# Short and long convolution of a Hyena block in one stage, with the value computed first and the table loaded in quarters

**Profiler page.** One profiled execution on the slowest core, in us unless ns is written; L12 is line 12 of the kernel. 1 busy time (PEld: TensorE's weight loads), 2 busy tenths in 40 slices (PEclk: granted clock), 3 DMA queues, 4 the chain that ended last, 5 costly groups with the idle time before them and its releaser, 6 DMA issues.

```text
span 2555.0 us, 37446 instructions; the slowest of 8 cores (2526.6 to 2555.0 us)
## 1 busy us (share of the span) xinstructions
PE 2075.9 (81%) x12368; PEld 1047.9 (41%) x12368; DVE 1021.1 (40%) x1689; ACT 936.0 (37%) x1496; POOL 765.4 (30%) x762
## 2 busy tenths in 40 slices
PE   4594658787757788999999797878477799999999
PEld 1232244444344433444444264444244344444444
DVE  4734153535545833213031524445476551312213
ACT  2241367878411026120203648687301054021120
POOL 0252406060034512342614042320154305143240
PEclk8697878888878899999999898989788899999999
DMA  9696725041253560745450044130553420322313
GB/s 223 90 213 155 173 51 126 33 121 38 39 171 107 169 91 9 99 67 75 68 73 1 1 105 99 57 91 15 136 182 94 116 34 8 59 33 34 50 17 132
DMA packets 204305, 220.91 MB, mean 86 GB/s; under 512 B 11670, under 2 KB 161463, under 8 KB 202679
## 3 DMA queue, kind: packets, MB, share of 16 engines
q0 software_dynamic: 105056, 75.32, 21.5%
q1 hardware_dynamic: 99064, 143.21, 17.5%
HBM read 251.85 MB, written 41.94 MB: 115 GB/s over the span
## 4 chain that ended last, share of the span: by engine, by line
PE 68%; ACT 8%; issue 8%; DVE 6%; DMA 5%; SPq 3%; POOL 1%; POOLq 1%; ACTq 0%; DVEq 0%
PE ps L1542 17%; PE ps L1527 16%; PE ps L813 5%; PE ps L1158 3%; PE ps L1514 3%; PE ps L387 3%; PE ps L1274 3%; SPq L211 2%; PE ps L828 2%; PE ps L1305 2%; PE ps L969 2%; ACT hT L664 2%; PE ps L954 2%; ACT PTc L1037 2%; ACT PT L1044 2%
## 5 line engine op out<-in xcount | busy, mean ns | idle before, releaser
L1527 PE MATMUL ps<-hT,wr 128*128 128x512 bf16 x2048 | 449.7, 382 | 17.6 <-ACT rl L1570 17.6
L1598 DVE SCALAR_TENSOR_TENSOR xT<-ps,modv,xT 128x512 f32<-128x512 f32 x256 | 192.1, 751 | 668.6 <-PE ps L1542 668.6
L1542 PE MATMUL ps<-yT,wr 128*128 128x512 bf16 x2048 | 445.3, 379 | 0.0
L1570 ACT ACTIVATE rl<-ps 128x512 bf16<-128x512 f32 x256 | 152.4, 597 | 612.8 <-PE ps L1527 602.3
L1636 POOL TENSOR_TENSOR yT<-rl 128x512 bf16<-128x512 bf16 x256 | 265.1, 1038 | 327.4 <-ACT rl L1570 327.2
L1527 PEld LDWEIGHTS ps<-hT,wr 128*128 128x128 bf16 x2048 | 200.3, 98 | 260.5 <-issue 24.9
L1542 PEld LDWEIGHTS ps<-yT,wr 128*128 128x128 bf16 x2048 | 199.4, 98 | 238.9
L1068 DVE TENSOR_TENSOR PT<-PT,ebt 128x576 bf16<-128x576 bf16 (+7 forms) x256 | 112.4, 448 | 133.9 <-ACT PT L1044 131.9
L1044 ACT ACTIVATE PT<-ps 128x576 bf16<-128x576 f32 (+7 forms) x256 | 157.8, 639 | 9.2 <-PE ps L969 6.3
L969 PE MATMUL ps<-yT,KTz 128*128 128x512 bf16 (+1 forms) x448 | 120.1, 348 | 46.4 <-ACT PT L1044 45.4
L813 PE MATMUL ps<-hT,wnext 128*128 128x512 bf16 x512 | 126.3, 391 | 6.7 <-ACTq L223 4.6
(11 more groups left out here) (166 smaller groups left out, 2914.9 us busy)
## 6 DMA issues: line engine op xcount, KB each, us to landing
fr<-fwdE SPq DMA_DIRECT2D x64, 256.0 KB, 4.6
kb<-khat SPq DMA_DIRECT2D x64, 256.0 KB, 3.9
fr<-invE SPq DMA_DIRECT2D x64, 256.0 KB, 4.2
wr<-w_up POOLq DMA_DIRECT2D x16, 1024.0 KB, 10.5
wr<-w_down POOLq DMA_DIRECT2D x16, 1024.0 KB, 8.8
ebt<-biasbank SPq DMA_DIRECT2D x16, 960.0 KB, 4.7
slab<-w_mod POOLq DMA_DIRECT2D x24, 512.0 KB, 10.3
oddt<-oddt SPq DMA_DIRECT2D x24, 512.0 KB, 8.8
```

What stands on the lines that cost most here:

```text
L1527: m = pe.matmul(BANK[n % 4], lhsT=ring[r % 4][:, k, (fc % 4) * 128:(fc % 4 + 1) * 128], rhs=hT[:, k, blk(b)], start=(k == 0), stop=(k == 7))
L1542: m = pe.matmul(BANK[n % 4], lhsT=ring[r % 4][:, fc, (dc % 4) * 128:(dc % 4 + 1) * 128], rhs=actT[:, fc, blk(b)], start=(fc == 0), stop=(f ...
L1570: act.activation(out=rl[n % 2][:, :], in_=BANK[n % 4], func=AF.Relu).then_inc(*sig("rl", l, fg, n))
L1598: dve.scalar_tensor_tensor(out=xT[:, dc, blk(b)], in0=BANK[n % 4], scalar=modv[:, l, 40 + dc:41 + dc], in1=xT[:, dc, blk(b)], op0=ALU.mult ...
```

**Starting point.**

| what | before |
|---|---|
| time, median of 3 runs (lowest to highest) | 2559.0 us (2555.96 to 2563.93) |
| profiled execution: its time / span of its slowest core | 2556.6 / 2555.0 us |
| spans of the eight cores | 2526.6 to 2555.0 us |
| mean granted TensorE clock of the cores | 0.902 to 0.912 |
| busy share: PE / DVE / ACT / POOL | 81% / 40% / 37% / 30% |
| chain that ended last: PE / ACT / issue / DVE / DMA / SP's queue | 68% / 8% / 8% / 6% / 5% / 3% |
| L1158, matmuls of the short convolution | 88.2 us busy, 384 of them |
| L1274, forward transform | 80.2 us busy for 512, 35.0 us idle before them, 32.0 of it for the tile `fr` |
| L1291, even inverse | 74.8 us busy for 256, 62.1 us idle before them, 48.8 of it for the tile `fr` |

**Reference program.**

```python
def short_conv(u, w, b):                      # width 3, centred, along the sequence
    ...
    for j in range(HY_SHORT):
        y = y + up[:, j:j + L] * w[j]
    return y

def hyena_mixer(u, ...):
    u = short_conv(u, conv_w, conv_b)
    x1, x2, v = jnp.split(u, 3, axis=-1)
    k = hyena_filters(L, f1_w, f1_b, f1_freq, f2_w, f2_b, f2_freq, f3_w)
    z = v.astype(jnp.float32)
    for o, gate in enumerate((x1, x2)):
        conv = two_sided_fft_conv(z, k[:, 0, o], k[:, 1, o])
        z = gate.astype(jnp.float32) * (conv + hy_bias[o].astype(jnp.float32) * z)
    return z.astype(u.dtype)

def trunk_layer(x, ...):
    ...
    u = h @ w_in
    ...
    y = jnp.concatenate([y_pool, y_hy, y_na], axis=-1) @ w_out
    x = x + gate1 * y
    ...
```

**Modification.** The stage boundary between the short and the long convolution is removed. The chunks of the short convolution are taken in the order value, first gate, second gate (`FCS`), and the transposes of the value for order 0 stand among the matmuls of the last eight steps. Four of the five ring tiles get addresses that the short convolution doesn't use, and are loaded while it runs; the fifth, and the first spectrum, wait for its last VectorE operation. The odd table is loaded in quarters: the first as soon as `hT` has been read, then the first two spectra, the second quarter, and the last two behind tile 6. Further spectra are requested one block later than before in relation to the tiles. TensorE does the even part of block 1 ahead of the odd part of block 0, and begins two of the four odd inverses ahead of the last two even ones. The second part of `w_out` has an address of its own and is loaded from the end of the last even inverse.

```diff
-    def load_odd(tab, key):
-        for q in range(4):
+    def load_odd(tab, key, quarters=range(4)):
+        for q in quarters:
...
+        FCS = (4, 5, 0, 1, 2, 3)
+        NKB, NF = 3, 5
+        ring = [A.s(f"fr{i}", [128, 1024], BF16) for i in range(NF - 1)]
...
         def pe_short():
             for n in range(24):
-                fc, b = n // 4, n % 4
+                x, b = n // 4, n % 4
+                fc = FCS[x]
...
+                if 16 <= n < 24:
+                    pe_transposes(0, (n - 16) // 4, n % 4)
 
         def act_short():
...
+                if n >= 17:
+                    act_zt(0, (n - 17) // 4, (n - 17) % 4)
+            act_zt(0, 1, 3)
...
-        sp.wait_ge(*at("hymm", l, 23))
-        load_odd(oddt, ("hy", l))
...
-        end_stage()
...
+            def inverse_odd(o, n, j0, j1):
...
+                elif n == 2 + o:
+                    pe.wait_ge(*at("om", l, o, 6))
...
+                for j in range(j0, j1):
+                    for ri in range(2):
+                        m = pe.matmul(INV[1][n], lhsT=Y1[:, ri * 8 + j, cc * 128:(cc + 1) * 128],
+                                      rhs=oddt[:, ri, j, tb * 512:(tb + 1) * 512], start=(j == 0 and ri == 0),
+                                      stop=(j == 7 and ri == 1))
...
                 forward(o, 0, 0)
-                for g in range(4):
-                    transposes(o, 1, g)
+                forward(o, 1, 0)
+                if o == 1:
+                    for g in range(4):
+                        pe_transposes(1, 1, g)
                 forward(o, 0, 1)
-                for j in range(1, 8):
+                forward(o, 1, 1)
+                for j in range(2, 8):
                     forward(o, j, 0)
                     forward(o, j, 1)
-                    if j >= 2:
-                        inverse_even(o, j - 2)
+                    inverse_even(o, j - 2)
+                inverse_odd(o, 0, 0, 5)
+                inverse_odd(o, 2 + o, 0, 5)
                 inverse_even(o, 6)
                 inverse_even(o, 7)
-                inverse_odd(o)
+                inverse_odd(o, 0, 5, 8)
+                inverse_odd(o, 1, 0, 8)
+                inverse_odd(o, 2, 0 if o else 5, 8)
+                inverse_odd(o, 3, 5 if o else 0, 8)
...
+                if o == 0:
+                    act.wait_ge(*at("hyu", l, 5))
...
+            def tile(t):
+                kind, o, j, ri = tiles[t]
                 if t >= NF:
                     pk, po, pj, pri = tiles[t - NF]
                     sp.wait_ge(*at("fmm" if pk == "f" else "ie", l, po, pj, pri))
...
+                elif t == NF - 1:
+                    sp.wait_ge(*at("hyu", l, 5))
+                sp_dma(ring[t % NF][:, :], (fwdE_d if kind == "f" else invE_d)[ri * 8 + j], f"fr{t % NF}", l, t)
+
+            def spectrum(k_):
+                n, m_ = divmod(k_, 2)
+                if k_ >= NKB:
+                    pn, pm = divmod(k_ - NKB, 2)
+                    sp.wait_ge(*at("prod", l, *divmod(pn, 8), 1 + 2 * pm))
+                elif k_ == 0:
+                    sp.wait_ge(*at("hyu", l, 5))
+                sp_dma(kb[k_ % NKB][:, :], khat[l, n // 8, n % 8, m_], f"kb{k_ % NKB}", l, n // 8, 2 * (n % 8) + m_)
+
+            for t in range(NF - 1):
+                tile(t)
+            sp.wait_ge(*at("hymm", l, 23))
+            load_odd(oddt, ("hy", l), (0,))
+            spectrum(0)
+            spectrum(1)
+            load_odd(oddt, ("hy", l), (1,))
+            for t in range(NF - 1, len(tiles)):
+                tile(t)
+                if t == 6:
+                    load_odd(oddt, ("hy", l), (2, 3))
+                kind, o, j, ri = tiles[t]
+                if kind == "f" and j >= (1 if o else 2):
+                    spectrum((o * 8 + j - 1) * 2 + ri)
+                elif kind == "i" and j == 5:
+                    spectrum((o * 8 + 7) * 2 + ri)
...
+        wo2 = A.at("wo2", [128, 2, D], BF16, TOP)
+        pool.wait_ge(*at("ie", l, 1, 7, 1))
+        pool.dma_start(out=wo2[:, :, :], in_=rows(w_out[l], 768, 1024, 0, D)).then_inc(*dsig("wo2", l))
         end_stage()
...
-            pool.dma_start(out=wo2[:, :, :], in_=rows(w_out[l], 768, 1024, 0, D)).then_inc(*dsig("wo2", l))
```

More of the change, by code:

```diff
@@ L1147, in hyena_phase @@
         acc = [A.s(f"acc{i}", [128, NT], F32) for i in range(2)]
+        TOP = A.mark()
         dsts = [x1T, x1T, x2T, x2T, vT, vT]
+        FCS = (4, 5, 0, 1, 2, 3)
+        NKB, NF = 3, 5
+        ring = [A.s(f"fr{i}", [128, 1024], BF16) for i in range(NF - 1)]
+        uv3 = A.s("uv3", [128, 256], F32)
+        A.reset(mark)
+        Y0 = A.s("Y0", [128, 3, 2, 256], BF16)
+        Y1 = A.s("Y1", [128, 16, 256], BF16)
+        Pt, T0, S0 = (A.s(n, [128, 512], F32) for n in ("Pt", "T0", "S0"))
@@ new lines, in hyena_phase, with pe_transposes @@
+        Om = [A.s(f"om{i}", [128, 512], F32) for i in range(2)]
+        UV = [A.s(f"uv{i}", [128, 256], F32) for i in range(3)] + [uv3]
+        kb = [A.s(f"kb{i}", [128, 512], F32) for i in range(NKB)]
+        ring.append(A.s("fr4", [128, 1024], BF16))
+        assert A.mark() <= TOP, (A.mark() - TOP, A.TOP - STAGE)
+        zt = A.at("zt", [128, 2, 8, 256], BF16, YT_OFF + 2 * 4096)
+        G = [Pt, T0, S0, Om[0]]
+        def pe_transposes(o, par, g):
+            n = (o * 2 + par) * 4 + g
+            if o == 1 and g == 0:
+                pe.wait_ge(*at("gated_v", l, 0, par, 3))
+                pe.wait_ge(*at("gated_p", l, 0, par, 2))
+                if par == 0:
+                    pe.wait_ge(*at("gst", l, 0, 1, 0))
+                    pe.wait_ge(*at("gst", l, 0, 0, 3))
+            elif o == 0 and g == 0 and par == 0:
+                pe.wait_ge(*at("hyu", l, 1))
+            if n >= 2:
+                po, pr, pg = (n - 2) // 8, ((n - 2) // 4) % 2, (n - 2) % 4
+                pe.wait_ge(*at("zt", l, po, pr, pg))
+            for tl in range(2):
+                for c in range(2):
+                    a = ((g * 2 + tl) * 128) * 2
+                    src = vT[:, c, a:a + 256].rearrange("p (t two) -> p t two", two=2)[:, :, par]
+                    m = pe.transpose(out=TR[o][n % 2][:, (tl * 2 + c) * 128:(tl * 2 + c + 1) * 128], in_=src,
+                                     identity=identb[:, :])
+            m.then_inc(*sig("ztr", l, o, par, g))
@@ new lines, in act_zt @@
+        def act_zt(o, par, g):
+            n = (o * 2 + par) * 4 + g
+            act.wait_ge(*at("ztr", l, o, par, g))
+            if o == 1 and g == 0:
+                act.wait_ge(*at("fmm", l, 0, 7, 1))
+                act.wait_ge(*at("omm", l, 0, 7))
+            act.copy(out=zt[:, par, g * 2:g * 2 + 2, :],
+                     in_=TR[o][n % 2][:, 0:512].rearrange("p (t c) -> p t c", t=2)).then_inc(*sig("zt", l, o, par, g))
+        TR = [[psT, BANK[5].bitcast(BF16)], [psT, BANK[3].bitcast(BF16)]]
@@ L1160, in pe_short @@
                 m.then_inc(*sig("hymm", l, n))
+                if 16 <= n < 24:
+                    pe_transposes(0, (n - 16) // 4, n % 4)
         def act_short():
             for n in range(24):
-                fc, b = n // 4, n % 4
+                x, b = n // 4, n % 4
+                fc = FCS[x]
                 act.wait_ge(*at("hymm", l, n))
[L1166 to L1169, removed]
+                if b == 0 and x >= 2:
+                    act.wait_ge(*at("hyu", l, x - 2))
+                act.copy(out=ust[x % 2][:, blk(b)], in_=BANK[n % 4])
+                act.activation(out=acc[x % 2][:, blk(b)], in_=BANK[n % 4], func=AF.Identity,
                                scale=sm(lo + C_CW + 6 + fc), bias=sm(lo + C_CB + fc)).then_inc(*sig("acc", l, n))
+                if n >= 17:
+                    act_zt(0, (n - 17) // 4, (n - 17) % 4)
+            act_zt(0, 1, 3)
         def dve_short():
-            for fc in range(6):
-                u, a, dst = ust[fc % 2], acc[fc % 2], dsts[fc]
-                dve.wait_ge(*at("acc", l, fc * 4 + 3))
+            for x in range(6):
+                fc = FCS[x]
+                u, a, dst = ust[x % 2], acc[x % 2], dsts[fc]
+                dve.wait_ge(*at("acc", l, x * 4 + 3))
                 dve.scalar_tensor_tensor(out=a[:, 1:NT], in0=u[:, 0:NT - 1], scalar=sm(lo + C_CW + fc), in1=a[:, 1:NT],
-                                         op0=ALU.mult, op1=ALU.add).then_inc(*sig("tapm", l, fc))
-                dve.wait_ge(*at("tapm", l, fc))
+                                         op0=ALU.mult, op1=ALU.add).then_inc(*sig("tapm", l, x))
+                dve.wait_ge(*at("tapm", l, x))
                 a_hi = a[:, 256:NT].rearrange("p (s t) -> p s t", t=256)[:, :, 0:1]
@@ L1185, in dve_short @@
                 dve.scalar_tensor_tensor(out=a_lo, in0=u_hi, scalar=nw[:, l, 6 + fc:7 + fc], in1=a_lo, op0=ALU.mult,
-                                         op1=ALU.add).then_inc(*sig("edge", l, fc))
-                dve.wait_ge(*at("edge", l, fc))
+                                         op1=ALU.add).then_inc(*sig("edge", l, x))
```

(69 more changed lines are left out.)

**Effect.** Run time went down by 2.9%.

The changed kernel takes 2483.4 us against 2557.5 us, a ratio of 0.9707 (95% interval 0.9686 to 0.9728): 74 us less. All ratios here, and the times in this text, are of executions in which no die ran at a lower clock than the other.

A forecast was written before the change was run, and what follows sets the result against it. The prediction saw no engine full, the loop held by turns through the transfer queue, and VectorE setting the pace after. Start 45, loop 20, odd inverse 14, w_out 13, less 4 for transposes: 88 us off 2559, so 2471, range 2445 to 2502.

The forecast's parts named there:

- the wait for `w_out`: End of both layers: the 6.9 us wait for the output weights' load goes, 13 us in all.
- the start: Before the first long-convolution loop: first block some 27 us sooner, of which 25 us kept in layer one, 20 in two.
- the loop: Long-convolution blocks: spectra requested later no longer block tiles; 8.3 us a block becomes about 7.4, 20 us over 22 blocks.
- the fourth block would wait for the rest of the table: Order 0: whole table, w_out and first tiles must still pass, roughly 7.5 MB or 36 us, so the fourth block waits.
- The odd inverse: End of each convolution: 20 of 64 matmuls move ahead into idle time, 4.3 us each time, about 14 us in all.
- The transposes: Inside the short convolution: they cost about 2 us a layer, 4 us in all.
- opposite case: Table's last half and w_out stall every block, 1.5 us over 32 blocks, 10 us each start: 2575 us; slower given 0.02.

**Why the prediction was right, and where it was not.**

The forecast was 2471 us, 88 us less, in a range of 2445 to 2502. The kernel took 2483.4 us, 74 us less. Direction and size held, but two terms were mis-sized in opposite ways, and a third, the wait for `w_out`, brought nothing. That the sum came out near is in part luck: the start brought 15 us less than forecast, `w_out` 13 less, and the loop 8 more.

**The main cause is the place of the filter spectra in the transfer queue.** Before, a spectrum's transfer waited for the products of an earlier block, and the ring tiles stood behind it in the same queue, so TensorE waited 80.8 us for tiles. With this one part alone the kernel ran 42 us faster than before (ratio 0.9836), and the wait for tiles was 16.9 us. With the spectra back in their old place in the changed kernel, 47 us of the 74 were lost (ratio 0.9891); by the traces 34 us went in order 0, where the blocked queue had the table to carry too, so 47 is more than the part itself is worth. In the order-1 convolution seven steps from block to block take 44.6 us in each kernel that has the new place, and 55.6 to 56.0 in those that haven't. What sets the pace there now is VectorE, which starts a block every 6.66 us.

**The loop: mechanism right, term too small.** The forecast took 0.9 us a block over 22 blocks, 20 us. VectorE's busy time had given 6.7 us a block, and the forecast added 0.7 for queueing that did not come. The steps behind the fourth block of order 0 and the first of order 1 were 19.7 us shorter per layer, 39 in all. With the spectra's place changed alone, some 11 us came back behind the eighth blocks, probably because VectorE still had work there, which was not tested; taken off, that leaves 28.

**The start: term too large.** The forecast had the first block some 27 us sooner, and kept 45 us by the fourth block over both layers. The first block came 18.3 us sooner and the fourth 14.9 a layer, 30 in all. The step that failed is that a quarter of the table is soon there: the second of its two 512 KB transfers took 16.9 us. It ran beside the 1536 KB of `w_out`, requested at the same moment on GpSimd's queue (16.6 us to land), and for 7 us of that time the two queues moved 507 and 506 packets, but 1.04 MB and 0.26 MB. The Trainium skill, in "DMA: Bandwidth & Descriptors", section "Queues, rings and completion order", says that each transfer engine takes turns between the queues that have work. The equal packet counts agree with that. The transfers that follow the quarter in its own queue are not the reason: with the meeting put back they were held until it had ended, and the quarter landed as late (16.6 us behind the last short matmul, 15.8 without the meeting). No run moved the load of `w_out` itself. The forecast that the fourth block would wait for the rest of the table held: that gap is 13 to 15 us, where the ones beside it are 5 to 6. With the last two quarters asked for later, order 0 gained only 2 us a layer.

How much of the start is the missing meeting? With the meeting put back and the table still in quarters the kernel took 12.5 us more (ratio 0.9756), and the first block still came 11.3 us a layer sooner than before. Some 2.6 us of that, on the slowest cores, is the transposes, which no longer stand ahead of it. So the larger part of the earlier start is the table no longer standing whole ahead of the first tiles. In that kernel the meeting ended only when GpSimd's own wait at it was over, 17.2 us for the load of `w_out`.

**The odd inverse: right.** 14 us were forecast. With all 64 matmuls behind the even inverse again, the kernel took 16 us more, 15 by the start times in its trace.

**The wait for w_out: it changed its place.** The forecast took off 13 us because the load had left the tail. It did leave it, and the output projection with its wait became 5 us shorter a layer, but GpSimd issued the load behind its last gating product, at 872.6 us, and the drain at the stage's end then lasted 7.7 us, as long as the load took to land. With the load issued ahead of the gating this wait vanished, and the kernel ran 14 us faster than changed (ratio 0.9654). The step that failed was to read the condition in the source and not the place in GpSimd's program.

**The transposes: right.** They made the short convolution 2.1 us a layer longer, 4 in all.

The terms as measured are 30 + 28 + 15 + 0 - 4 = 69 us, against 70 by the medians of the cores and 74 on the slowest core. Only their sum is measured behind the eighth blocks, 4 us; that it is 15 gained and 11 lost is taken from the runs in which one of the two was changed alone.

The forecast also named an opposite case, 2575 us by transfers stalled at the start and late spectra. It did not occur: order 0 as a whole was 5.7 us a layer shorter than before, its gap at the table's last half included. Its sum does not come out either: 1.5 us over 32 blocks and 10 at each of two starts are 68 us beyond 2559, which is 2627.

**What to carry to other kernels.**

In a queue that issues in program order, a transfer that waits for a late event delays all behind it, so put each request where its wait is already over; ask this before counting what any engine has to do. A queue is also not alone: look at what another queue carries at the same moment, and in packets of what size. When a stage boundary is taken away, look for what had been holding it: here it was transfers, and they have to pass all the same. And a load moved earlier in the source has moved only if nothing slow stands ahead of it in the issuing engine's own program.

**What the runs showed of the hardware.**

Two queues with work took the same number of packets, not of bytes. From 696 to 703 us GpSimd's queue moved 507 packets and 1.04 MB, SyncE's 506 packets and 0.26 MB, 2 KB and 512 bytes a packet. The table's transfer, in small packets, landed 0.5 to 1.5 us behind the load with the large ones, on every core and in both layers.

GpSimd's drain at a stage's end lasted until the load that it had issued had landed: 7.7 us beside a load of 7.7 us, 17.2 us beside one of 17.0, and no such wait where the load had landed earlier. The load's own instruction takes 0.76 us in the profile. The Trainium skill says why that is so short, in "Perfetto Trace Analysis", section "DMA Instruction — SWDGE (GPSIMD)": the reported end is that of writing the descriptors, not of moving the data. This trace agrees, 0.76 us against 7.7 to land. Whoever reads only GpSimd's busy rows doesn't see this wait, it stands in the chain alone.

VectorE, once it sets the pace, does so evenly: in order 1 seven block steps took 44.6 us in each of the six kernels with the new place, whatever else was changed in them.
